# Eight slots for the v blocks of a PEER expert sweep, four of them beside the common ring

## The diff under test

The v blocks get semaphores of their own (`v_ready`) and eight slots: the four of `raw`, and four rows of `work` at 4096, where the gate tables were staged. The four additional slots are first loaded after the waits for the gate and activation stores, ahead of the `keys` load in layer 0; from then on each v load is issued eight blocks ahead. The first blocks of `w1` are issued four blocks earlier in the last turn of layer 0, into the slots of `raw` that v no longer needs. The counts that ScalarE waits for on `raw_ready` leave the v blocks out, and `y_rows` moves to another place in `work`.

```diff
--- before.py
+++ after.py
@@ -136,6 +136,11 @@
     _r += 0 if _name[0] == "v" else _count
 BLOCKS = _m
 AHEAD = 10 + LEAD
+
+
+def v_blocks_before(m):
+
+    return sum(N_KEYS for v in ("v0", "v1") if m >= M0[v] + N_KEYS)
 
 SEGS = ((0, 0, CTX), (1, CTX, LAT))
 
@@ -348,12 +353,15 @@
         col_key = region(2, ND, at=col_at)
         col_g = region(ND)
         assert place[0] <= after_topk
+        assert M0["v0"] % RING == M0["v1"] % RING == M0["w1"] % RING
+        v_slots = [raw[:, (M0["v0"] + j) % RING, :] for j in range(RING)] + [
+            work[:, 4096 + n * D:4096 + (n + 1) * D] for n in range(RING)]
         g_in = tuple(t[:, :, :].rearrange("p r d -> p (r d)").bitcast(F32).rearrange("p (c x) -> p c x", c=NCHUNK)
                      for t in (w_hi, w_lo))
 
         hf_flat = hf[:, :, :].rearrange("p k t -> p (k t)")
         uv_rows = (hf_flat[:, 0:2 * D], uv_work, uv_stat[:, :], hots[:, 0:2 * D])
-        y_rows = region(NT, D, at=4096)
+        y_rows = region(NT, D, at=res_at + (2 * A_PAIRS + WBUFS) * ND)
 
 
         small_loaded = sem("small_loaded")
@@ -361,6 +369,7 @@
         first_loaded = sem("first_loaded")
         mod_raw = [sem(f"mod_raw{j}") for j in range(MOD_SLOTS)]
         raw_ready = [sem(f"raw_ready{j}") for j in range(RING)]
+        v_ready = [sem(f"v_ready{j}") for j in range(2 * RING)]
         consts_ready = sem("consts_ready")
         pads_ready = sem("pads_ready")
         iota_ready = sem("iota_ready")
@@ -546,18 +555,26 @@
                 stream(f"u{layer}", 0, N_KEYS, 4)
 
                 name, v0 = f"v{layer}", M0[f"v{layer}"]
-                after = ["w1", None][layer]
-                stream(name, 0, RING, RING)
+
+                def load_v(n, at):
+
+                    sp.dma_start(v_slots[at % len(v_slots)], one(io[name], n)).then_inc(v_ready[at % len(v_slots)], 16)
+
+                for j in range(RING):
+                    sp.wait_ge(lo_ready, R0[name] + j - RING + 1)
+                    load_v(j, j)
                 for s in range(2):
                     sp.wait_ge(g_stored[s], 16 * (layer + 1) * (NCHUNK // 2))
                     sp.wait_ge(a_stored[s], 16 * (layer + 1) * (SPILL // 4))
+                for j in range(RING, 2 * RING):
+                    load_v(j, j)
                 if layer == 0:
                     sp.wait_ge(s_done, HS)
                     sp.dma_start(keys[:, :, :], io["keys"][1]).then_inc(keys_loaded, 16)
 
                 for j in range(RES):
                     sp.wait_ge(block_done, v0 + j + 1)
-                    load(name, j + RING, v0 + j)
+                    load_v(j + 2 * RING, j)
                     if j - SPAN in PIECE_AT:
                         n = PIECE_AT.index(j - SPAN)
                         gates(0, 0, n)
@@ -567,13 +584,13 @@
                 def turn(i, final):
 
                     for j in range(TURN):
-                        if final and j >= TURN - RING and not after:
+                        if final and j >= TURN - 2 * RING and (layer or j >= TURN - RING):
                             return
                         sp.wait_ge(block_done, i * TURN + (v0 + RES + j + 1))
-                        if not final or j < TURN - RING:
-                            load(name, i * TURN + (RES + j + RING), v0 + j)
+                        if not final or j < TURN - 2 * RING:
+                            load_v(i * TURN + (RES + j + 2 * RING), j)
                         else:
-                            load(after, j - (TURN - RING), v0 + j)
+                            load("w1", j - (TURN - 2 * RING), v0 + j)
                         span, at = j // SPAN, j % SPAN
                         if at in PIECE_AT and not (final and span):
                             gates(i, span + 1, PIECE_AT.index(at))
@@ -724,7 +741,7 @@
 
             def high(i, step, m, wait_free=True):
 
-                count = i * (16 * step // RING) + 16 * (m // RING + 1)
+                count = i * (16 * step // RING) + 16 * ((m - v_blocks_before(m)) // RING + 1)
                 act.wait_ge(raw_ready[m % RING], count)
                 if wait_free:
                     act.wait_ge(block_done, i * step + (m - RING + 1))
@@ -1826,27 +1843,27 @@
                 pe.wait_ge(proj_taken, r0 + N_KEYS)
                 v0 = M0[f"v{layer}"]
 
-                def block_of(s, weights, first=False, final=False):
+                def block_of(v_rows, weights, first=False, final=False):
 
                     for half in range(2):
                         for t in range(ND_TILES):
                             last = mm(ps[:, Y_DENSE[NT - ND_TILES + t] + half, :], weights[:, t * P:(t + 1) * P],
-                                      raw[:, s, half * 512:(half + 1) * 512], start=first, stop=final)
+                                      v_rows[:, half * 512:(half + 1) * 512], start=first, stop=final)
                         if final and half == 0:
                             last.then_inc(y_done, 1)
                     last.then_inc(block_done, 1)
 
                 def spilled(i, j, final=False):
 
-                    s = (v0 + j) % RING
-                    pe.wait_ge(raw_ready[s], i * (16 * 8 // RING) + 16 * ((v0 + RES + j) // RING + 1))
+                    s = j % (2 * RING)
+                    pe.wait_ge(v_ready[s], i * 16 + 16 * ((layer * N_KEYS + RES + j) // (2 * RING) + 1))
                     pe.wait_ge(w_ready, i * 8 + (layer * SPILL + j + 1))
-                    block_of(s, wf[:, j % WBUFS, :], final=final)
+                    block_of(v_slots[s], wf[:, j % WBUFS, :], final=final)
 
                 for j in range(RES):
-                    s = (v0 + j) % RING
-                    pe.wait_ge(raw_ready[s], 16 * ((v0 + j) // RING + 1))
-                    block_of(s, res[:, j, :], first=j == 0)
+                    s = j % (2 * RING)
+                    pe.wait_ge(v_ready[s], 16 * ((layer * N_KEYS + j) // (2 * RING) + 1))
+                    block_of(v_slots[s], res[:, j, :], first=j == 0)
                 with pe.Fori(0, SPILL // 8 - 1) as i:
                     for j in range(8):
                         spilled(i, j)
```

## What the kernel has to compute

```python
def peer(h, w_q, sub_keys, u_tab, v_tab):
    ...
    idx = jnp.take_along_axis(cidx, pos, axis=-1).reshape(T, PEER_HEADS * PEER_TOPK)
    g = jax.nn.softmax(top_s, axis=-1).reshape(T, PEER_HEADS * PEER_TOPK).astype(x.dtype)

    def chunk_fn(args):
        xc, ic, gc = args
        uc = jnp.take(u_tab, ic, axis=0)
        a = jnp.einsum('cd,ckd->ck', xc, uc)
        wgt = gc * jax.nn.gelu(a, approximate=False)
        vc = jnp.take(v_tab, ic, axis=0)
        return jnp.einsum('ck,ckd->cd', wgt, vc)
```

## Baseline

| | |
|---|---|
| median of 3 runs | 2441.66 us (2440.49 to 2442.93) |
| the profiled execution: its own time | 2441.64 us |
| its span in the profile | 2439.8 us |
| PE busy | 2304.3 us (94%) |
| DVE / ACT / POOL busy | 1517.0 / 856.6 / 1117.4 us |
| PE busy at L1833, the v sweeps of both layers | 889.1 us |
| PE idle ahead of L1833 | 17.4 us |
| moved by DMA | 735.75 MB, mean 302 GB/s |

### Profiler output for the unedited kernel

How to read it: one execution, slowest core, us unless ns; L and a number is a source line. 1 busy time by engine, 2 the same in 40 slices (tenths; PEclk the granted TensorE clock), 3 DMA queues, 4 the chain that set the end, 5 groups by cost and what they waited for, 6 DMA issues and landing times.

```text
span 2439.8 us, 38280 instructions
## 1 busy us (share of the span) xinstructions
PE 2304.3 (94%) x12229; PEld 1700.8 (70%) x12229; DVE 1517.0 (62%) x3606; ACT 856.6 (35%) x1679; POOL 1117.4 (46%) x673
## 2 busy tenths in 40 slices
PE   6999999999978999999989789989999999999998
PEld 4777899999976444444468489989999954444443
DVE  3444699888756344444558747998887444555545
ACT  3344344666543000000044444756665510000002
POOL 2513477777787111111149444877778931111110
PEclk8999999999999999999999899999999999999999
DMA  8737646999999899999833023569999999999994
GB/s 324 285 123 274 243 155 223 360 366 367 368 416 416 328 371 379 388 360 376 324 104 95 0 89 118 173 227 363 366 362 374 400 379 388 402 396 399 399 402 179
DMA packets 182072, 735.75 MB, mean 302 GB/s; under 512 B 20432, under 2 KB 21712, under 8 KB 146768
## 3 DMA queue, kind: packets, MB, share of 16 engines
q1 hardware_dynamic: 116016, 392.47, 43.8%
q0 software_dynamic: 36864, 268.45, 28.1%
q10 hardware_dynamic: 29088, 73.54, 7.7%
HBM read 682.35 MB, written 52.04 MB: 301 GB/s over the span
## 4 chain that ended last, share of the span: by engine, by line
PE 70%; DVE 13%; DMA 10%; POOL 3%; ACT 2%; issue 1%; SPq 1%; DVEq 0%; ACTq 0%; POOLq 0%
PE ps L1833 31%; PE ps L1547 9%; PE ps L1548 9%; PE ps L1549 9%; DMA raw<-in_v 6%; PE ps L1818 5%; POOL w_lo L605 2%; DVE ps L1272 2%; PE ps L1594 2%; DMA work<-in_uv,picked 1%; DVE ps L1355 1%; DVE work L1357 1%; PE ps L1760 1%; DMA hots<-in_uv,picked 1%; DMA uv_stat<-in_uv,picked 1%
## 5 line engine op out<-in xcount | busy, mean ns | idle before, releaser
L605 POOL TENSOR_TENSOR w_lo<-raw,w_hi 128x1024 fp32r<-128x1024 f32 x330 | 790.3, 2401 | 514.4 <-ACT w_hi L731 513.1
L1833 PE MATMUL ps<-raw,work 128*128 128x512 f32 x2048 | 889.1, 595 | 17.4 <-DMA raw<-in_v 15.5
L1547 PE MATMUL ps<-h_hi,w_hi 128*128 128x256 f32 (+1 forms) x2560 | 774.2, 302 | 32.2 <-POOL w_lo L605 31.4
L1548 PE MATMUL ps<-h_lo,w_hi 128*128 128x256 f32 (+1 forms) x2560 | 753.7, 294 | 0.0
L1549 PE MATMUL ps<-h_hi,w_lo 128*128 128x256 f32 (+1 forms) x2560 | 753.5, 294 | 0.0
L1833 PEld LDWEIGHTS ps<-raw,work 128*128 128x128 f32 x2048 | 387.7, 190 | 517.6 <-issue 493.8
L1547 PEld LDWEIGHTS ps<-h_hi,w_hi 128*128 128x128 f32 x2560 | 491.4, 192 | 56.7 <-POOL w_lo L605 41.7
L1548 PEld LDWEIGHTS ps<-h_lo,w_hi 128*128 128x128 f32 x2560 | 492.2, 192 | 0.0
L1549 PEld LDWEIGHTS ps<-h_hi,w_lo 128*128 128x128 f32 x2560 | 491.3, 192 | 0.0
L731 ACT ACTIVATE w_hi<-raw 128x1024 fp32r<-128x1024 f32 x330 | 347.3, 1055 | 76.2 <-DMA raw<-in_u 22.5
L986 ACT ACTIVATE ga<-ga (+1 forms) x256 | 53.0, 207 | 802.5 <-DVE hf L1418 223.0
(11 more groups left out here) (201 smaller groups left out, 2344.3 us busy)
## 6 DMA issues: line engine op xcount, KB each, us to landing
raw<-in_u SPq DMA_DIRECT2D x256, 512.0 KB, 5.7
raw<-in_v SPq DMA_DIRECT2D x256, 512.0 KB, 7.7
a_dram<-ga ACTq DMA_DIRECT2D x96, 256.0 KB, 7.1
g_dram<-work ACTq DMA_DIRECT2D x16, 1536.0 KB, 10.5
work<-in_mod_w SPq DMA_DIRECT2D x45, 512.0 KB, 7.0
hots<-in_mod_w SPq DMA_DIRECT2D x44, 512.0 KB, 6.4
work<-a_dram ACTq DMA_DIRECT2D x88, 256.0 KB, 8.4
raw<-in_wq SPq DMA_DIRECT2D x32, 512.0 KB, 5.6
```

The source lines that it names most:

```text
L605: nc.gpsimd.tensor_tensor(w_lo[:, m % RING, :], raw[:, m % RING, :], w_hi[:, m % RING, :].bitcast(F32), ALU.subtract).then_inc(lo_ready, 1)
L1547: mm(out, w_hi[:, s, cols], h_hi[:, k, first:], start=n == 0, stop=False)
L1548: mm(out, w_hi[:, s, cols], h_lo[:, k, first:], start=False, stop=False)
L1833: last = mm(ps[:, Y_DENSE[NT - ND_TILES + t] + half, :], weights[:, t * P:(t + 1) * P], raw[:, s, half * 512:(half + 1) * 512], start=firs ...
```

## Measured

New time over old: 0.992, so faster.

| | before | after |
|---|---|---|
| median | 2442.3 us (2440.49 to 2445.21, 4 runs) | 2420.48 us (2419.3 to 2425.0, 4 runs) |
| ratio after / before | | 0.992, 95% interval 0.9902 to 0.9937 |
| the profiled execution: its own time, its span | 2441.64, 2439.8 us | 2425.0, 2423.2 us |
| PE busy | 2304.3 us | 2293.1 us |
| moved by DMA | 735.75 MB | 735.75 MB |

The ratios in this document are estimates from all runs and lie up to about 0.001 off the quotient of the two medians (here 0.9911). The profiled execution after is 4.5 us above its median, so the two traces account for 16.6 us of span: 6.1 in layer 0's sweep, 11.7 in layer 1's, and 1.2 lost between the sweeps.

The account below looks back on a forecast made before the run. The prediction took TensorE to bound the v sweeps, with DMA itself the limit in layer 1. It took off 5.5 us in layer 0 and 4 in layer 1, 9.5 together, giving 2432 us, range 2427 to 2439.

Parts of the forecast that it names:

- TensorE bounds the sweep; the 15.5 us that it sat idle for v blocks are all that can be recovered: v sweeps of both layers: TensorE 889.1 us busy, 17.4 idle, of which 15.5 until a v block landed, the most recoverable.
- Layer 0, 5 to 6 us, the two stalls for v loads: Layer 0's v sweep: stalls of 4.0 and 2.0 us, shortened by earlier v loads; 5 to 6 us taken off.
- DMA is the limit, more slots add no bandwidth, only a prefetch of 2 MB: Layer 1's v sweep: 415 GB/s needed, 395 moved; a prefetch worth some 5 us of transfer, 3 to 5 taken off.
- The forecast's own credit: Layer 1, while resident blocks leave room: one prefetch of 2 MB, some 5 us of transfer, not all usable.
- The waits should reappear as VectorE waiting for gates: v sweeps: the rest of the idle time should reappear as VectorE waiting for gates or gathered rows; no separate size.
- Slower, if gates come late by 2 us in each span: Longer v backlog delays gate pieces beyond 17 us, 2 us in each of twelve spans: about 2456 us; slower, chance 0.05.

## Review

### Why the prediction was wrong

- **"TensorE bounds the sweep; the 15.5 us that it sat idle for v blocks are all that can be recovered": wrong as a ceiling.** The stretches themselves, first matmul of a sweep to the first transpose behind it, shrank by 6.1 us (449.9 to 443.8) in layer 0 and 11.7 (455.2 to 443.5) in layer 1, 17.8 together. In layer 1 PE busy fell too, from 445.1 to 440.9 us for the same 1024 matmul instructions: the granted clock was 1.00 in both, so 4.2 us of waiting had stood in the busy column. The Trainium skill, Perfetto Trace Analysis, "Summary: the profiler window per engine type", says that the profiler's end of a TensorE instruction is an estimated one; the 4.2 us agree with it.
- **Layer 0, 5 to 6 us, the two stalls for v loads: right in size, 6.1, and partly by luck.** The fifth block's load left ahead of the 1 MB `keys` load and its stall, 3.9 us in the trace, is gone, as is the one of 2.4 us near 1088 us. Two things that the forecast left out nearly cancel. `keys` then stood ahead of the ninth block: its load took 19.7 us and cost 2.4 us. And 2.2 us of busy time went too, most of it clock: before, the granted clock fell to its lower level (1.2 instead of 2.4 GHz) behind each of the two stalls, after, behind the one that is left (0.70 from 814 to 818 us). The windows before:

```profile
803.00:806.00 3.00, 3.00 (x4) 0.53 1.02 425
1089.00:1092.00 3.00, 3.00 (x5) 0.52 1.03 421
```

- **Layer 1, "DMA is the limit, more slots add no bandwidth, only a prefetch of 2 MB": the step that failed.** The forecast set the demand (415 GB/s) against what had been moved (395) and took the latter for a property of DMA. It depended on the distance. DMA does have a ceiling there, but it lies near 410 GB/s: with 6.3 MB of additional loads the part of the sweep behind its 32 resident blocks (the spilled part) still ran at 409 and the sweep grew by 19.9 us. With v loads issued only four blocks ahead DMA moved 381 GB/s in the resident and 400 in the spilled part, with eight 401 and 410, and the sweep took 443.5 us instead of 455.2: 11.7 us, not 3 to 5. The forecast's own credit, 2 MB moved early, is in it and was sized right (20 GB/s over 110 us, 2.2 MB, about 5 us); 6.8 us of higher rate in the spilled part were missing: so much came back with eight ahead there alone.
- **"The waits should reappear as VectorE waiting for gates": right in kind, small in size.** Gate pieces now take 16.8 us instead of 11.4 because v loads stand ahead of them on the queue, against an allowance of five blocks, 17 us. TensorE waited for VectorE's weights 2.6 us in the whole of layer 1. The gathers landed as fast as before (8.9 to 9.2 us, 8.8 to 9.1 before). VectorE did wait longer in layer 1's sweep, for gates 37.1 us instead of 28.4 and for gathered rows 14.2 instead of 2.6, but it had this time to spare.
- **"Slower, if gates come late by 2 us in each span": didn't happen,** but the mechanism exists: with the 6.3 MB of additional loads on the queue of the gates, TensorE waited 15.4 us for weights in layer 1.

The main cause of the measured outcome: the distance at which v loads are issued. With eight slots in their new place but the distance put back to four blocks the kernel took 2436.8 us, ratio 0.9994 to the kernel before; with five it took 2431.0 us (0.9957), with six 2422.9 (0.9926), with eight 2420.5 (0.992). A longer distance lets DMA move 2.2 MB more while TensorE multiplies resident blocks (401 GB/s there instead of 381), and holds its rate nearer to the ceiling afterwards (410 instead of 400; 4 slices of about 10 us below 400 GB/s instead of 8). In layer 0 the place of the `keys` load, which changed with the distance, has a share that was not measured apart. With the long distance in layer 1's spilled part alone its sweep took 448.4 us; with it in the resident part alone 458.6, where a pause, in which the rate fell to 45 GB/s, gave back some of what was prefetched; with both 443.5. Five ahead is no clean step on this way: its one trace has 455.9 us for that sweep, with the clock lowered behind stalls.

The Trainium skill, Perfetto Trace Analysis, "Identifying the Most-Contended Engine", advises against reading DMA occupancy and for its utilization of the memory. This case agrees: the DMA share of the spilled part was 1.01 at 400 and 1.02 at 410 GB/s, and only the GB/s column, slice by slice and beside a run with more distance, told a loaded DMA from one at its ceiling.

What stays open: the medians differ by 21.8 us and the traces by 16.6. The profiled execution after was the slowest of its four, and where the faster ones save the rest no trace shows; by the later runs of the kernel before (2438.9 and 2438.4 us) the change is worth about 18 us.

### What to carry to other kernels

A measured transfer rate below the demand need not be a ceiling. Find the highest slices of the GB/s row first (here up to 415 in the spilled part, beside a mean of 400), and ask whether an issue that waits for a buffer could leave the queue short. Where a stretch waits for its bytes, a longer issue distance can pay twice, by prefetching while demand is low (4.9 us here) and by holding the rate (6.8 us), and the first part pays only if the distance is kept: shortening it again makes a pause. Price a wait by the length of its stretch, before and after, and not by the idle column, which leaves out waiting that stands as busy time and what a lowered clock costs behind the stall. Expect small loads on the same queue (gates here) to land later by what now stands ahead of them.

### What was unexpected of the hardware

- A load's time from issue to landing is no constant of the kernel: 512 KB v loads took 8.9 us (median) with four ahead and 11.5 and 14.6 us with eight, and with five ahead those in the chain took 15.3 to 17.5, while 1 MB gathers on another queue stayed at about 9 us (medians). The longer queue delayed its own loads and not the gathers. The Trainium skill, DMA: Bandwidth & Descriptors, "Queues, rings and completion order", says that each DMA engine takes turns between the queues that have work, packet by packet; the trace agrees, as the gathers' 8.9 to 9.2 us against 8.8 to 9.1 before show.
- This mixture of loads ran at 409 to 412 GB/s in three kernels with eight ahead, and 6.3 MB more of it cost 19.9 us instead of the 15.4 that the bytes take.
- A stall of TensorE can cost more than its idle time. Behind stalls of 2.3, 2.4, 3.9, 4.1 and 4.2 us the granted clock fell to its lower level, 0.51 to 0.61 over the next 3 to 6 us. The length of the stall alone does not decide it: behind one of 2.8 us in layer 0, in the kernel with eight ahead through the spilled blocks only, it stayed at 1.00.
- The time of one kernel spreads more widely than a few runs suggest: 20 later runs of the kernel before lay between 2430.13 and 2447.07 us, its first three between 2440.49 and 2442.93.
